# The small convolution's bf16 casts on ScalarE, with V' fetches, copies and output waits moved

### What does this kernel compute?

```python
hn = rms_norm(h, pre_norm_w)
z = hn @ w_in + b_in                       # 2048 -> 5 x 1024 columns
x_lru, g_lru, u_conf, g_conf = ...
xc = causal_depthwise_conv(x_lru, lru_conv_w, lru_conv_b)      # width 4
r = sigmoid(xc @ w_gate_a + b_a); i = sigmoid(xc @ w_gate_x + b_x)   # block-diagonal
log_a = -8 * r * softplus(-lam); a = exp(log_a)
u = sqrt(1 - exp(2 * log_a)) * (i * xc)
h_t = a_t * h_{t-1} + u_t                                      # the scan
y_lru = h * silu(g_lru)
v = u_conf[:, :1024] * sigmoid(u_conf[:, 1024:])
v = causal_depthwise_conv(v, dw_w, dw_b)                       # width 31
y_conf = (silu(layer_norm(v)) @ pw_w + pw_b) * silu(g_conf)
out = x + rms_norm(concat(y_lru, y_conf) @ w_out, post_norm_w)
```

### What was edited?

- ScalarE makes the bf16 cast straight from the convolution's bank, with the bias added (Identity activation). The casts leave GpSimd. VectorE's read of the same bank now waits for ScalarE's.
- The own-token casts stand on ScalarE behind `casts(2j-1)` and ahead of `decay(False, j-1)`; the P casts stand behind `mult`, two ahead of and one behind `silu_g`.
- In the first stage, `copy_t(1)` stands ahead of the squares of tile 2, `copy_t(8)` ahead of the GLU of (1,1), and transposes(9) behind `ua(2,1)`.
- `stats(15)` stands one gc block later.
- The first matmuls of the output projection wait bank by bank, and for all of YC only at cc 8.
- The fetches of V' stand later in SyncE's order.

```diff
@@ tensor
-            T_AT = {2: (9, None), 3: (10, 11), 4: (12, 13), 5: (14, 15), 6: (16, None), 7: (None, None)}
+            T_AT = {2: (None, 9), 3: (10, 11), 4: (12, 13), 5: (14, 15), 6: (16, None), 7: (None, None)}
...
             def gates(own, j, t):
-                e.wait_ge(S.p_xcb, chain_n(own, j, t))
+                e.wait_ge(S.a_xcb, chain_n(own, j, t))
...
                 if m == 0:
-                    stats(15)
                     conv4(True, 7, 0)
                     conv4(True, 7, 1)
                 elif m == 1:
+                    stats(15)
                     gates(True, 7, 0)
...
-            e.wait_ge(S.v_pw, 16)
...
+                if cc == 8:
+                    e.wait_ge(S.v_pw, 16)
                 for dsl in range(4):
+                    if cc == 0 and dsl < 3:
+                        e.wait_ge(S.v_pw, 13 + dsl)
                     outproj(0, dsl, cc)
@@ scalar (copy_t also so on vector)
             for i in range(1, 6):
+                if i == 2:
+                    copy_t(1)
                 squares(i)
-                copy_t(i - 1)
+                if i != 2:
+                    copy_t(i - 1)
...
+            copy_t(8)
             sigmoid_b(1, 1)
-            copy_t(8)
...
+            def cast_xc(own, j, t):
+
+                t0, n = (OT if own else PT)[t]
+                e.wait_ge(S.t_cv, chain_n(own, j, t))
+                e.activation(out=(XCBO if own else XCBP)[:, t0:t0 + n], in_=PSB[chain_bank("cv", own, j, t)][:, 0:n],
+                             func=AF.Identity, bias=vcol("lcb", j)).then_inc(S.a_xcb, 1)
...
                     casts(2 * j - 1)
+                    cast_xc(True, j - 1, 0)
+                    cast_xc(True, j - 1, 1)
                     decay(False, j - 1)
...
                     mult(True, j - 1)
+                cast_xc(False, j, 0)
+                cast_xc(False, j, 1)
                 silu_g(j, 0)
                 silu_g(j, 1)
+                cast_xc(False, j, 2)
...
+            cast_xc(True, 7, 0)
+            cast_xc(True, 7, 1)
             casts(15)
@@ vector
             def evac_xc(own, j, t):
-                e.wait_ge(S.t_cv, chain_n(own, j, t))
+                e.wait_ge(S.a_xcb, chain_n(own, j, t))
@@ gpsimd
-            def cast_xc(own, j, t):
-                t0, n = (OT if own else PT)[t]
-                e.wait_ge(S.v_xc, chain_n(own, j, t))
-                e.tensor_copy(out=(XCBO if own else XCBP)[:, t0:t0 + n],
-                              in_=(XO if own else XP)[:, t0:t0 + n]).then_inc(S.p_xcb, 1)
@@ sync
+            ship_v(3)
+            ship_v(4)
             fetch_v(0)
-            ship_v(3)
-            fetch_v(1)
-            ship_v(4)
             ship_v(5)
-            fetch_v(2)
             ship_v(6)
             ship_v(7)
+            fetch_v(1)
+            fetch_v(2)
             fetch_v(3)
```

More of the change, by code:

```diff
@@ L28 @@
 SEMS = (
-    "v_on t_t1 t_t2 v_t1 v_t2 v_one d_vd2 v_xo d_dg4 d_wout0 d_wout1 d_wout2 d_wout3 d_dg0 d_dg1 t_np v_np v_row d_x0 d_x1 d_x2 d_x3 d_vecs d_flag d_npre d_wga d_wgx "
+    "a_xcb v_on t_t1 t_t2 v_t1 v_t2 v_one d_vd2 v_xo d_dg4 d_wout0 d_wout1 d_wout2 d_wout3 d_dg0 d_dg1 t_np v_np v_row d_x0 d_x1 d_x2 d_x3 d_vecs d_flag d_npre d_wga d_wgx "
     "d_win0 d_win1 d_win2 d_win3 d_win4 d_win5 d_pw d_npost d_xe0 d_xe1 d_out0 d_out1 "
     "d_vd0 d_vd1 d_vp0 d_vp1 d_vp2 d_vp3 "
-    "p_iota p_xcb "
+    "p_iota "
     "v_set v_sd v_rs v_hb v_tr v_v v_vh v_vfix v_xp v_xfix v_xc v_i v_u v_hin v_hst v_scan v_yl v_c "
@@ L918, in _ @@
             prep(12)
+            glu(2, 1)
             copy_t(9)
-            glu(2, 1)
             glu_h(2)
@@ L1216, in _ @@
             for j in range(8):
-                if j > 0:
-                    cast_xc(True, j - 1, 0)
-                    cast_xc(True, j - 1, 1)
                 if j < 7:
@@ L1222, in _ @@
                 load_win(23 + 2 * j)
-                cast_xc(False, j, 0)
-                cast_xc(False, j, 1)
-                cast_xc(False, j, 2)
                 load_win(22 + 2 * j)
@@ L1233, in _ @@
                 e.dma_start(out=PW[ci], in_=pw_d[ci * 128:(ci + 1) * 128, :]).then_inc(S.d_pw, 16)
-            cast_xc(True, 7, 0)
-            cast_xc(True, 7, 1)
             load_win(38)
```

### Where does the old version spend its time?

One profiled execution on the slowest core, in us unless ns is written; L12 is line 12 of the kernel. 1 busy time (PEld: TensorE's weight loads), 2 busy tenths in 40 slices (PEclk: granted clock), 3 DMA queues, 4 the chain that ended last, 5 costly groups with the idle time before them and its releaser, 6 DMA issues.

```text
span 637.7 us, 11047 instructions; the slowest of 8 cores (630.2 to 637.7 us)
## 1 busy us (share of the span) xinstructions
PE 590.8 (93%) x3928; PEld 323.7 (51%) x3928; DVE 319.1 (50%) x467; ACT 302.5 (47%) x466; POOL 85.6 (13%) x129
## 2 busy tenths in 40 slices
PE   4589799599999999999999999989999999999995
PEld 1578655255555555555555555544555444444442
DVE  4345464352123474839393938477725723443453
ACT  2357566252114666574848484725996003122121
POOL 1000020000101131313131413142110000000000
PEclk9999999799999999999999999999999999999998
DMA  7996389996696453555353534258999400633342
GB/s 178 240 260 202 139 166 243 219 187 118 113 171 109 75 94 62 91 106 101 65 103 61 101 67 83 34 85 137 161 174 175 195 1 34 228 134 133 133 166 98
DMA packets 30406, 83.56 MB, mean 131 GB/s; under 512 B 11249, under 2 KB 11377, under 8 KB 26993
## 3 DMA queue, kind: packets, MB, share of 16 engines
q0 software_dynamic: 11952, 43.52, 39.6%
q1 hardware_dynamic: 18402, 39.34, 19.5%
HBM read 115.82 MB, written 10.55 MB: 198 GB/s over the span
## 4 chain that ended last, share of the span: by engine, by line
PE 67%; DMA 9%; DVE 9%; ACT 8%; issue 5%; DVEq 0%; POOL 0%; ACTq 0%; SPq 0%; POOLq 0%
PE ps L319 34%; PE ps L592 17%; DMA win<-w_in_r 5%; PE ps L582 4%; DMA xs<-xo 4%; PE ps L471 3%; PE ps L444 3%; DVE ip L1002 2%; PE ps L310 2%; ACT L732 1%; DVE ip L997 1%; ACT xmp L732 1%; DVE xmp L982 1%; ACT rp L727 1%; PE ps L480 1%
## 5 line engine op out<-in xcount | busy, mean ns | idle before, releaser
L319 PE MATMUL ps<-hnt,win 128*128 128x512 bf16 (+3 forms) x1616 | 298.6, 342 | 15.3 <-DMA win<-w_in_r 7.5
L319 PEld LDWEIGHTS ps<-hnt,win 128*128 128x128 bf16 x1616 | 142.4, 101 | 144.6 <-issue 22.9
L815 ACT ACTIVATE jk<-ps 128x512 bf16<-128x512 f32 x32 | 19.1, 597 | 110.3 <-PE ps L592 110.0
L319 PE MATMUL ps<-hntp,win 128*128 128x32 bf16 (+2 forms) x640 | 67.9, 258 | 3.5 <-DVE hntp L863 3.1
L592 PE MATMUL ps<-wout,yl 128*128 128x512 bf16 x256 | 60.0, 379 | 1.2 <-DVE yc L1134 1.2
L592 PE MATMUL ps<-wout,yc 128*128 128x512 bf16 x256 | 60.0, 379 | 0.0
L319 PEld LDWEIGHTS ps<-hntp,win 128*128 128x128 bf16 x640 | 44.7, 98 | 24.0 <-issue 3.9
L1177 POOL DMA_DIRECT2D win<-w_in_r x40 | 21.4, 536 | 224.6 <-PE ps L319 192.8
L618 ACT ACTIVATE jk<-xs 128x2048 bf16<-128x2048 f32 (+1 forms) x17 | 32.4, 1905 | 27.8 <-DMA xs<-xo 23.3
L1145 DVE TENSOR_TENSOR outt<-ps,npost 128x512 f32<-128x512 f32 x32 | 22.0, 690 | 46.1 <-ACT jk L815 46.0
L592 PEld LDWEIGHTS ps<-wout,yl 128*128 128x128 bf16 x256 | 25.0, 98 | 31.6 <-issue 1.6
(11 more groups left out here) (120 smaller groups left out, 665.7 us busy)
## 6 DMA issues: line engine op xcount, KB each, us to landing
win<-w_in_r POOLq DMA_DIRECT2D x40, 512.0 KB, 7.1
dg<-taps POOLq DMA_DIRECT2D x16, 640.0 KB, 7.3
xs<-xo SPq DMA_DIRECT2D x8, 1024.0 KB, 12.4
xs<-xp SPq DMA_DIRECT2D x8, 1024.0 KB, 9.7
wout<-w_out POOLq DMA_DIRECT2D x16, 512.0 KB, 14.2
xe<-xo SPq DMA_DIRECT2D x8, 1024.0 KB, 5.8
out<-outt SPq DMA_DIRECT2D x32, 256.0 KB, 2.2
vd<-v SPq DMA_DIRECT2D x8, 264.0 KB, 9.2
```

Of the source, the lines that this page charges most:

```text
L319: ins = e.matmul(out, lhsT=WIN[q % NWIN][:, k, :], rhs=rhs(k), start=(k == 0), stop=(k == KT - 1))
```

### How long did it take before?

| | |
|---|---|
| time, median of 3 runs | 639.94 us (639.47 to 640.53) |
| the profiled execution's own time | 639.23 us |
| its span on the slowest core | 637.7 us |
| TensorE matmul busy | 590.8 us (93%) |
| VectorE busy | 319.1 us (50%) |
| ScalarE busy | 302.5 us (47%) |
| GpSimd busy | 85.6 us (13%), of it 31.0 us in the 24 casts of P blocks |
| granted TensorE clock, 330 to 380 us | 1.00 |
| TensorE busy, 60 to 120 us | 48.23 of 60 us, DMA share 0.79 |
| TensorE busy, 280 to 330 us (rounds) | 48.89 of 50 us |
| TensorE busy, 520 to 640 us | 110.18 of 120 us |

### Did it help?

The edit hardly moved the run time (+0.23%).

The changed kernel takes 641.32 us, median of 10 runs (640.21 to 642.41), against 640.04 us before on the same chip: a ratio of 1.0023 with a 95% interval of 1.0013 to 1.0033, about 1.5 us slower. The profiled execution took 641.81 us. The medians are over all runs, but the ratios leave out those in which the cores of a die ran in a slower state with a lower clock (one of the ten before, 658.31 us). From here on, a gain or loss in us beside an interval is the ratio times 640.

A forecast was written before the change was run, and what follows sets the result against it. The prediction took a closed loop over TensorE, ScalarE and VectorE to set the rounds. Its sum, 10.9 - 1.5 - 1.2 - 2.5 = 5.7 us slower, gave 645.6 us, range 640.5 to 650.5 us.

The forecast's parts named there:

- the casts' loss: In the rounds: two own casts cost about 1.35 us, P casts 0.2 us more; seven rounds times 1.55 us, about 10.9 us lost.
- the gain of the later stats matmul: At stats(15), one block later: saves perhaps 1.5 us of TensorE's 2.3 us wait.
- the gain of the first stage: Copies 1 and 8 stand earlier: 2.5 us taken of their 6.1 and 3.1 us waits, as a weight load follows, DMA busy at 0.79.
- The mechanism: In the rounds: a closed loop over TensorE, ScalarE and VectorE without visible slack; the change puts two own casts into it, ahead of decay.
- The fear that the layer norm would start too late: Behind the later stats matmul: the layer norm starts later, so only perhaps 1.5 of the 2.3 us are saved.
- Output projection: At the output projection: the bank-wise waits save its 1.2 us wait.
- The forecast's other side: ScalarE's 5.08 us idling absorbs the casts: rounds lose 2.8 us, first stage gives 4, end 3.5; about 635.2 us. Faster: chance 0.13.

### Why was the prediction wrong in size and right in direction?

The forecast was 5.7 us slower, 645.6 us; measured were 641.32 us, 1.5 us slower. The main cause of the loss: the casts on ScalarE prolong six rounds by 1.27 us each, 7.6 us in all, and about 1.1 of the 1.27 us is the two own casts (`cast_xc(True, ...)`, 128x512 each), which stand on a closed loop over three engines. With the casts alone moved the kernel took 8.0 us more. It ends only 1.5 us slower because the other moves give nearly all of it back: with all of the change but the casts it took 5.6 us less than before.

The steps that failed are three terms of the forecast's sum: the casts' loss, put at 10.9 us, was 7.6; the gain of the later stats matmul, put at 1.5 us, was 4.2; the gain of the first stage, put at 2.5 us, was 0.7. The first two erred to the same side, the third partly made up for them. Term by term:

- **The mechanism: TensorE, ScalarE and VectorE wait for each other in a closed loop that sets the round, and the own casts stand on it.** Right. From `casts` (conv31's result to bf16, the first work behind ScalarE's wait) to the own gate ScalarE took 4.77 us before and 5.92 us after, without a gap. With the own casts put ahead of `casts`, where ScalarE idles, the kernel took 3.9 us less than the changed one; with the own casts back on GpSimd and only the casts of the earlier tokens (P) on ScalarE, 6.3 us less.
- **"Seven rounds times 1.55 us makes about 10.9 us": too large by 3.3 us, the largest error.** It was 6 times 1.27 = 7.6 us. Two casts back to back cost 1.15 us and not 1.35, since each starts 0.57 us after the one before it, though a single one is listed at 0.67. The P casts cost 0.13 us by the timeline (0.17 as a mean with them alone) and not 0.2. And round 1 pays nothing: before the change ScalarE idled 1.00 and 1.51 us ahead of its own gates there. The slack was read in one round in the middle and taken for all.
- **The matmul group that sums the layer norm's statistics (`stats(15)`) one block later: said 1.5 us, measured 4.2 us (3.3 to 5.0) with that move alone, an error of 2.7 us.** TensorE's wait of 2.3 us was all lost time: the stretch from the seventh scan to the pointwise projection shrank by 2.5 us. The fear that the layer norm would start too late did not come true; the wait for the gate projection's bank grew from 0.3 to 0.6 us only. The forecast also left out the clock. Two of eight cores of the kernel before, the slowest among them, ran part of the 4 us behind the wait at the lower granted clock and took 1.67 us more for the stretch. That this makes up the other 1.7 us of the gain is likely and not shown: in the profiled execution a core that had kept the clock ended only 0.2 us ahead of the slowest. (The Trainium skill, TensorE: Matmul & The Clock Gate, section "HAM oscillation — how this bites in real kernels", names waits between bursts of matmuls, longer ones than here and for DMA, as what brings the half clock; the 0.65 behind the 2.3 us wait on one core agrees with it, the 1.00 behind the same wait on another does not.)
- **First stage: said 2.5 us, measured 0.7 us (0.1 to 1.3) with those moves alone.** The step named the reason, the weight load with the DMA busy, but did not apply it fully. The copies' waits did shrink by 3.3 us in the profiled cores; the chain's weight load then began 2.25 us sooner and lasted 3.03 us longer. Why it lasted longer, and which of the moves gives the 0.7 us, was not tried.
- **Output projection, whose first matmuls wait bank by bank: said 1.2 us; the stretch up to its first matmul shrank by 1.34 us.** Right by the timelines; it was not run alone.
- **The forecast's other side, in which ScalarE's 5.08 us of idling take up the casts.** It did not happen: the idle time is 5.08 us in both kernels, as the casts were put behind the wait that causes it. With the own casts ahead of that wait the idle time is used and the kernel is 2.4 us faster than before (1.7 to 3.2).

The sum now: 7.6 - 4.2 - 1.3 - 0.7 = 1.4 us, against 1.5 measured. That it fits so well is partly luck. The three gains add up to 6.2 us, and measured together they gave 5.6 us (4.6 to 6.6). Some 0.3 us that the end of the kernel, behind the first matmul of the output projection, takes longer is not in the sum, and its cause is open. By the timelines moving the own casts ahead should give 5.2 us, and the times gave 3.9 us, with an uncertainty of about 1 us; the first stage differs by some us from core to core and from run to run.

### What carries over to other kernels?

An engine that is 47% busy may still have no free microsecond where work is put: what counts is whether the new instruction stands ahead of or behind the in-order wait on the loop. Count slack in every round, the first and last too, before multiplying. When a TensorE wait of a few us is taken away, look at the granted clock behind it on all cores; the slowest core sets the time, and it may be one that lost the clock. And a bundle of changes can hide its parts: here the casts lost 7 to 8 us, the rest gave 5.6 us, and the kernel with all moves but the casts is the fastest measured relative to before.

### What did the runs show of the hardware that was not expected?

- After the same 2.3 us wait of TensorE the granted clock stayed at 1.00 on some cores and fell on others. It fell on 2 of 8 cores of the kernel before (78.1 us for the stretch from the seventh scan to the pointwise projection, against 76.4 us on the other six), on 4 of 8 with the first-stage moves alone, and on 8 of 8 with the casts alone, where TensorE also waits more in the rounds ahead. These are one execution of each kernel, and what decides it was not isolated. Where the wait was gone, the stretch took 73.9 to 74.0 us on all cores of the five kernels without it.
- Two ScalarE activations in a row, 128x512 from a bank, take 1.25 us together, while one alone is listed with 0.67 to 0.69 us: in a chain the second adds about 0.57 us.
